# Feed-forward products of a float32 encoder layer: the up product as seven block products of eight, the down product run product by product

### What does this kernel compute?

```python
def rmsnorm(x, g):
    return x * lax.rsqrt(jnp.mean(x * x, axis=-1, keepdims=True) + EPS) * g

def layer(x, ...):
    ...                                  # two attention branches, gates
    x = x + mixed @ w_out                # 768x1024 @ 1024x1024
    h = rmsnorm(x, g_mlp)
    u = jnp.square(jax.nn.relu(h @ w_up))    # 768x1024 @ 1024x4096
    return x + u @ w_down                    # 768x4096 @ 4096x1024
# and a last rmsnorm with g_final
```

### What was edited?

The up product of a step becomes seven block products over a two by two split of w_up (256 columns by 512 rows) and of the turned activations (512 rows by 384 tokens): per product two outputs of four row chunks, 168 matmuls of 384 columns in a step. The sums of the activation blocks (T1 to T4) are made once, before step 0; those of the weight blocks (S1 to S4) in every step, on DVE, beside the four sums for w_down that were there. All weights of a step are now fourteen operands of 128x1024, cut by ACT into four shared high buffers and by POOL into their low parts. ACT copies partial products out of the banks, DVE adds them, ACT does relu and square. The down product runs product by product over its three row tiles, with six banks for X and Y. S1 and S2 of the next step stand in DVE's program between the adds of the second product, S3 and S4 behind those of the third and the fourth. Buffers in SBUF are placed by hand. The core of the diff:

```diff
+UP = [("A11", "B11", "A", True), ("A12", "B21", "E", True), ("S2", "T2", "A", False), ("S1", "T1", "C", True),
+      ("S3", "T3", "A", False), ("S4", "B22", "C", False), ("A22", "T4", "A", False)]
+DOWN = [("B11", "X", True), ("T1", "Y", True), ("T2", "X", False), ("T3", "X", False), ("T4", "X", False),
+        ("B21", "Z", True), ("B22", "Y", False)]
-DOWN_ORDER = [(r, n) for n in range(7) for r in range(2)] + [(2, n) for n in range(7)]
+DOWN_ORDER = [(r, n) for n in range(7) for r in range(3)]
+W_HI_SLOT = [0, 1, 2, 3, 0, 1, 2, 3, 0, 1, 2, 0, 1, 2]
...
+            # gpsimd
+            def cut_w(i, m):
+                home = W_HOMES[m]
+                pool.wait_ge(w_cut, i * W_COUNT + m + 1)
...
+                pool.tensor_tensor(w_lo[home][:, :], w_raw[home][:, :], w_hi[W_HI_SLOT[m]][:, :].bitcast(F32),
+                                   ALU.subtract).then_inc(w_ready, 1)
...
+            def half_step(i):
+                for m in (6, 7, 8, 9, 10):
+                    cut_w(i, m)
+                cut_u(i, U_A22)
+                cut_u(i, U_A12)
+                cut_w(i, 11)
+                cut_u(i, U_S4)
+                cut_w(i, 12)
+                cut_w(i, 13)
...
+            with pool.Fori(1, MLP_STEPS) as i:
+                cut_w(i, 0)
+                cut_w(i, 1)
+                cut_w(i, 2)
+                cut_w(i, 3)
+                cut_u(i, U_A11)
+                cut_w(i, 4)
+                cut_w(i, 5)
+                half_step(i)
...
+            # tensor
+            def up(i, n, first=False):
+                w, b, which, start = UP[n]
+                home, hi = W_HOMES[n], W_HI_SLOT[n]
+                pe.wait_ge(w_ready, i * W_COUNT + n + 1)
+                for c in range(2):
...
+                    for k in range(4):
+                        pe.matmul(out, whi[:, k, cols], a_hi[b][:, k, :], start=start and k == 0, stop=False,
+                                  skip_group_check=True)
+                        pe.matmul(out, whi[:, k, cols], a_lo[b][:, k, :], start=False, stop=False, skip_group_check=True)
+                        last = pe.matmul(out, wlo[:, k, cols], a_hi[b][:, k, :], start=False, stop=k == 3,
+                                         skip_group_check=True)
+                    last.then_inc(up_done, 1)
+            def down(i, r, n, first=False):
...
+                if n in (2, 3, 4):
+                    pe.wait_ge(added, i * DOWN_COUNT + down_at(r, n - 1 if n > 2 else 0))
...
             with pe.Fori(1, MLP_STEPS) as i:
-                for v in range(8):
-                    up(i, v)
-                pe.wait_ge(added, i * 24)
-                all_down(i)
+                for n in range(7):
+                    up(i, n)
+                for r, n in DOWN_ORDER:
+                    down(i, r, n)
...
+            # scalar
+            def up_half(i):
+                keep(i, 0, 0)
+                keep(i, 0, 1)
+                square(i, 0)
+                square(i, 1)
+                cut_own(i, 4)
+                keep(i, 2, 0)
+                keep(i, 2, 1)
+                cut_u(i, U_A11)
+                cut_own(i, 5)
...
+            def down_half(i):
+                cut_own(i, 9)
+                cut_own(i, 10)
+                cut_u(i, U_A22)
...
+            # vector
+            def down_half(i, more=True):
+                add_down(i, 0, 0)
+                add_down(i, 1, 0)
+                sum_u(i, 5)
+                cut_u(i, U_S2)
+                add_down(i, 2, 0)
+                cut_u(i, U_S3)
+                add_down(i, 0, 1)
+                add_down(i, 1, 1)
+                if more:
+                    sum_w(i + 1, "S1")
+                    sum_w(i + 1, "S2")
+                add_down(i, 2, 1)
+                for r in range(3):
+                    add_down(i, r, 2)
+                if more:
+                    sum_w(i + 1, "S3")
+                for r in range(3):
+                    add_down(i, r, 3)
+                if more:
+                    sum_w(i + 1, "S4")
+                for r in range(3):
+                    add_down(i, r, 4)
```

More of the change, by code:

```diff
@@ L55 @@
 STATS = STAT_A + B_GROUPS * STAT_B
[L58 to L67, removed]
@@ L82 @@
[L82 to L99, removed]
+RING_SHIFT = 4
+U_A11, U_S1, U_S2, U_S3, U_A22, U_A12, U_S4 = range(7)
+U_LO_AT = [U_S4, U_S1, U_S2, U_S3, U_A22, U_A12, U_S4]
@@ new lines @@
+ADDS = [(0, 0), (1, 1), (0, 1), (1, 1), (1, 0), (0, 0), (0, 1)]
+DOWN_ORDER = [(r, n) for n in range(7) for r in range(3)]
+UP_COUNT, DOWN_COUNT = 2 * len(UP), len(DOWN_ORDER)
+W_NAMES = [w for w, _, _, _ in UP] + [w for w, _, _ in DOWN]
+W_COUNT = len(W_NAMES)
+W_HOME = {w: w for w in W_NAMES} | {"S3": "A21", "T3": "B12"}
+W_HOMES = [W_HOME[w] for w in W_NAMES]
+W_HI_SLOT = [0, 1, 2, 3, 0, 1, 2, 3, 0, 1, 2, 0, 1, 2]
+W_SUMS = ["S1", "S2", "S3", "S4", "T1", "T2", "T3", "T4"]
+W_LOADED = ["A11", "A12", "A21", "A22", "B11", "B12", "B21", "B22"]
@@ L102, in weight_blocks, with down_at, down_end @@
+ACTS = ["B11", "B21", "T1", "T2", "T3", "T4", "B22"]
+def down_at(r, n):
+    return DOWN_ORDER.index((r, n)) + 1
+def down_end(n):
+    return max(down_at(r, n) for r in range(3))
+FINISHED = [(3, down_at(0, 4)), (4, down_at(1, 4)), (5, down_at(2, 4)), (0, down_at(0, 6)), (1, down_at(1, 6)),
+            (2, down_at(2, 6))]
+OUTPUT_AT = {(1, 5): 0, (2, 5): 1, (0, 6): 2, (1, 6): 3}
 def weight_blocks():
@@ L466, in build @@
         q_scale = sb(ctx, "q_scale", [P, STAT_A])
+        XN_AT = (nc.sbuf_base + 31) // 32 * 32
+        xn2 = placed(XN_AT, "xn2", [P, 2, D])
+        for j in range(3):
+            u_raw.append(placed(XN_AT + j * U_BLOCK, f"u_raw{4 + j}", [P, 2, HALF]))
+            u_lo.append(placed(XN_AT + j * U_BLOCK, f"u_lo{4 + j}", [P, 2, HALF], F32R))
+        rope_qc = sb(ctx, "rope_qc", [P, PROMPT_TILES, HD])
+        rope_qs = sb(ctx, "rope_qs", [P, PROMPT_TILES, HD])
+        rope_kc = sb(ctx, "rope_kc", [P, PROMPT_TILES, HD])
+        rope_ks = sb(ctx, "rope_ks", [P, PROMPT_TILES, HD])
+        x_rms_row = sb(ctx, "x_rms_row", [P, TOK])
+        band_mask = sb(ctx, "band_mask", [P, 3 * P])
+        class_mask = sb(ctx, "class_mask", [P, 3, 8])
+        rope_b = sb(ctx, "rope_b", [P, 10, 2, 16])
+        neg_max = sb(ctx, "neg_max", [P, STATS])
+        den = sb(ctx, "den", [P, STATS])
+        MAIN_AT = (nc.sbuf_base + 31) // 32 * 32
+        X2_AT = MAIN_AT + 7 * A_BLOCK
+        UP_AT = X2_AT + TILES * D * 4
         main = ExitStack()
@@ L631, in build @@
         x2_landed = [sem(f"x2_landed{i}") for i in range(TILES)]
+        gain_fin_in = sem("gain_fin_in")
+        w_landed = {w: sem(f"w_landed_{w}") for w in W_LOADED}
+        w_summed = sem("w_summed")
+        w_cut = sem("w_cut")
+        w_ready = sem("w_ready")
+        raw_kept = sem("raw_kept")
+        t_summed = sem("t_summed")
+        t_cut = sem("t_cut")
+        t_ready_pool = sem("t_ready_pool")
+        t_ready_dve = sem("t_ready_dve")
+        up_done = sem("up_done")
+        up_kept = sem("up_kept")
+        up_added = sem("up_added")
         relu_done = sem("relu_done")
@@ L646, in build, with slot_of @@
         assert N_UNITS % 2 == 0 and len(units) % 2 == 0
-        FIRST_SLOT = N_CHUNKS % RING
         assert RING == 2 * KC
+        def slot_of(n):
+            return (n + RING_SHIFT) % RING
+        assert [slot_of(plan.start["wo0"] + k) for k in range(KC)] == list(range(KC))
         def free_of(sems, n):
@@ L712, in build, with w_view, wait_used, wait_summed @@
         mix_order = [s[1] for s in steps if s[0] == "mix_hi"]
[L714 to L727, removed]
+        up_bank = {"A": score_ps, "E": out_ps, "C": unit_ps}
+        down_bank = {"X": [out_ps[0], out_ps[1], turn_ps[0]], "Y": [turn_ps[1], unit_ps[0], unit_ps[1]],
+                     "Z": [score_ps[0], score_ps[1], score_ps[0]]}
+        turn_hi_base = len(plan.split_no)
+        hi_no = {s: j for j, s in enumerate(s for s in steps if s[0] == "turn2" and s[1] < 3)}
+        def w_view(tensor, m):
+            return tensor[:, :].rearrange("p (k c) -> p k c", c=2 * P if m < 7 else COLS)
+        def wait_used(eng, i, m):
+            if m < 7:
+                eng.wait_ge(up_done, i * UP_COUNT + 2 * (m + 1))
+            else:
+                eng.wait_ge(down_done, i * DOWN_COUNT + down_end(m - 7))
+        def wait_summed(eng, i, name):
+            eng.wait_ge(w_summed, i * 8 + (W_SUMS.index(name) + 1))
+        def wait_landed(eng, i, name):
+            eng.wait_ge(w_landed[name], i * 16 + 16)
         block = ctx.enter_context(nc.Block())
@@ L786, in _, with load_w @@
[L786 to L790, removed]
+            def load_w(i, name):
+                k, j = int(name[1]) - 1, int(name[2]) - 1
+                if name[0] == "A":
+                    src = w_up[j * 4 * P:(j + 1) * 4 * P, bass.ds(i * COLS + k * 2 * P, 2 * P)]
+                    dst = w_view(w_raw[name], 0)
+                else:
```

(158 more changed lines are left out.)

493 lines of the change are left out of this document (253 added, 240 removed).

### Where does the old version spend its time?

The page is one execution under the profiler, slowest core; times in us unless marked ns, Lnnn a source line. Parts: engine busy times, 40 slices in busy tenths (PEclk is TensorE's granted clock), DMA queues, the critical chain, the costliest instruction groups (busy, mean ns, idle before and its releaser), DMA issues.

```text
span 1110.7 us, 16639 instructions
## 1 busy us (share of the span) xinstructions
PE 1091.0 (98%) x6138; PEld 973.7 (88%) x6138; DVE 617.8 (56%) x1042; ACT 443.8 (40%) x873; POOL 449.0 (40%) x270
## 2 busy tenths in 40 slices
PE   7999999999999999999999999999999999999997
PEld 6877788888889999999788989899998989898995
DVE  6456544545553345124425866757575756657577
ACT  6626555555655312133225523334241424334323
POOL 4412011020112314143722757557373747557360
PEclk9999999999999999999999999999999999999999
DMA  9520110202020302032422031222222031222202
GB/s 302 180 62 15 30 48 1 78 1 77 1 72 8 101 16 95 1 96 76 189 76 75 2 104 50 76 76 76 76 74 77 1 111 40 77 74 76 76 0 113
DMA packets 46325, 77.09 MB, mean 69 GB/s; under 512 B 6721, under 2 KB 17345, under 8 KB 46273
## 3 DMA queue, kind: packets, MB, share of 16 engines
q1 hardware_dynamic: 43904, 72.09, 19.7%
q10 hardware_dynamic: 2368, 4.30, 1.0%
HBM read 73.17 MB, written 3.19 MB: 69 GB/s over the span
## 4 chain that ended last, share of the span: by engine, by line
PE 95%; DVE 3%; ACT 1%; issue 1%; DMA 0%; SPq 0%; DVEq 0%; ACTq 0%
PE unit_ps L867 13%; PE unit_ps L868 12%; PE unit_ps L869 12%; PE score_ps L869 8%; PE score_ps L868 8%; PE score_ps L867 8%; PE out_ps L1011 3%; PE unit_ps L1054 3%; PE unit_ps L1052 3%; PE unit_ps L1053 3%; PE turn_ps L987 3%; PE turn_ps L1052 2%; PE turn_ps L1053 2%; PE turn_ps L1054 2%; PE out_ps L1054 2%; PE out_ps L1052 2%
## 5 line engine op out<-in xcount | busy, mean ns | idle before, releaser
L816 POOL TENSOR_TENSOR ring_lo<-ring_whole,ring_hi 128x512 fp32r<-128x512 f32 x172 | 226.1, 1345 | 400.6 <-ACT ring_hi L1151 400.6
L867 PE MATMUL score_ps<-act_hi,ring_hi 128*128 128x384 f32 x512 | 171.3, 335 | 0.0
L868 PE MATMUL score_ps<-act_lo,ring_hi 128*128 128x384 f32 x512 | 171.1, 334 | 0.0
L869 PE MATMUL score_ps<-act_hi,ring_lo 128*128 128x384 f32 x512 | 171.1, 334 | 0.0
L867 PE MATMUL unit_ps<-ring_hi,act_hi 128*128 128x512 f32 x336 | 144.0, 428 | 1.4 <-DVE act_lo L1856 1.4
L868 PE MATMUL unit_ps<-ring_lo,act_hi 128*128 128x512 f32 x336 | 132.1, 393 | 0.0
L869 PE MATMUL unit_ps<-ring_hi,act_lo 128*128 128x512 f32 x336 | 132.0, 393 | 0.0
L835 POOL TENSOR_TENSOR ring_lo<-ring_whole,ring_hi 128x1024 fp32r<-128x1024 f32 x32 | 79.0, 2479 | 120.1 <-DVE tx_raw L1564 120.1
L1151 ACT ACTIVATE ring_hi<-ring_whole 128x512 fp32r<-128x512 f32 x172 | 103.1, 626 | 30.3 <-DMA ring_whole<-in_w_in 11.9
L867 PEld LDWEIGHTS score_ps<-act_hi,ring_hi 128*128 128x128 f32 x512 | 96.1, 188 | 0.3
L868 PEld LDWEIGHTS score_ps<-act_lo,ring_hi 128*128 128x128 f32 x512 | 96.1, 188 | 0.3
(11 more groups left out here) (244 smaller groups left out, 2151.2 us busy)
## 6 DMA issues: line engine op xcount, KB each, us to landing
ring_whole<-in_w_up SPq DMA_DIRECT2D x64, 256.0 KB, 4.4
ring_whole<-in_w_down SPq DMA_DIRECT2D x64, 256.0 KB, 2.9
ring_whole<-in_w_in SPq DMA_DIRECT2D x48, 256.0 KB, 4.5
ring_whole<-in_w_in SPq DMA_DIRECT2D x64, 128.0 KB, 2.8
ring_whole<-in_w_out SPq DMA_DIRECT2D x16, 256.0 KB, 3.8
xT<-in_x_turned SPq DMA_DIRECT2D x16, 192.0 KB, 4.0
x_in<-in_x_prompt SPq DMA_DIRECT2D x4, 512.0 KB, 8.0
ring_whole<-in_w_a_out SPq DMA_DIRECT2D x16, 128.0 KB, 3.0
```

The lines of the kernel that those rows point to most:

```text
L816: pool.tensor_tensor(ring_lo[:, slot, :], ring_whole[:, slot, :], ring_hi[:, slot, :].bitcast(F32), ALU.subtract).then_inc(lo_cut, 1)
L867: pe.matmul(out, sta[0], mov[0], start=first, stop=False)
L868: pe.matmul(out, sta[0], mov[1], start=False, stop=False)
L869: return pe.matmul(out, sta[1], mov[0], start=False, stop=last)
```

### What were the times without the change?

| what | value |
|---|---|
| time, median of 3 (lowest to highest) | 1113.26 us (1112.84 to 1113.77) |
| profiled execution, its own span | 1110.7 us |
| PE busy | 1091.0 us (98%) |
| DVE / ACT / POOL busy | 617.8 / 443.8 / 449.0 us (56 / 40 / 40%) |
| chain that ended last | PE 95%, DVE 3%, ACT 1%, issue 1% |
| granted TensorE clock | 0.999 of full speed |
| longest wait of PE in the list of waits | 5.7 us, once, for ACT at the beginning |

### What happened to the run time?

New time over old: 1.0426, so slower.

The kernel after takes 1161.03 us (median; 1159.49 to 1162.23) against 1113.25 us before: ratio 1.0426, 95% interval 1.0411 to 1.0441. It is 48 us slower. The forecast was slower, with 1138 us and a range from 1103 to 1158 us; the time lies 3 us above that range.

The account below looks back on a forecast made before the run. The prediction took PE to bound the kernel: 33.3 us gained, against about 14 (fifth up product), 35 (fourth down product), 5 elsewhere and 4 at the start, 25 us more: 1138 us, range 1103 to 1158.

Parts of the forecast that it names:

- fewer up matmuls: Up product: 24 of 192 matmuls dropped per step at 0.173 us each, 4.2 us a step, 33.3 us gained over 8 steps.
- wait before the fifth up product: Up phase: the operand's low part stands on POOL behind u's first block; about 2 us PE idle, about 14 us summed.
- wait before the fourth down product, with the slow matmuls behind it: Down phase: needed adds stand on DVE behind S1 and S2; 3 to 6 us, 35 us summed; slow matmuls not mentioned.
- late cuts of POOL elsewhere: Remaining places in the steps: about a microsecond a step for POOL's late cuts, 5 us summed.
- the start: Before the third up product of the start: sums of activations must be ready after only two products, 4 us lost.
- the end: After the last matmul: the prediction gave no term for it.
- The strongest other way: DVE wins turns over POOL, adds come in time, only the fifth up wait remains: about 1098 us; chance of faster 0.23.

### Why was the prediction right in direction and 23 us short?

The main cause of the slowdown: in the down phase of a step DVE now also makes the four sums of weight blocks (S1 to S4) for the next step, and POOL has more low parts to cut there. DVE's work with both inputs in SBUF and POOL's cuts exclude each other, so PE waits there for one or the other. With the four sums of steps 1 to 7 left out the kernel took 1123.99 us in place of 1161.03, and a down phase 30.4 us in place of 35.4.

The prediction's terms, each against what the runs and traces gave (the measured side is of profiled executions; that of the kernel after is 1.2 us above its median):

| term | predicted, us | measured, us | from |
|---|---|---|---|
| fewer up matmuls | -33.3 | -30.5 | an unhindered up phase is 29.48 us, before 33.29: 8 times 3.81 |
| wait before the fifth up product | +14 | +11.9 | 31.18 - 29.48, 7 times |
| wait before the fourth down product, with the slow matmuls behind it | +35 | +37.7 | down phases with and without the sums of weights: 6 times 5.06, and 37.98 - 30.68 in step 0 |
| late cuts of POOL elsewhere | +5 | +11.2 | down phases without these sums, against before: 30.38 - 29.02 six times, 1.6 and 1.4 in steps 0 and 7; 0.8 to 1.1 us of each are waits for POOL, the rest was not looked for |
| the start | +4 | +18 | 5.1 us later start; up phase of step 0 44.3 us, not 35.2 - 3.8 |
| the end | 0 | +1.4 | from the last matmul's start to the end, 9.2 us against 7.8 |
| sum | +25 | +49.6 | span: +49.6 |

**The start was the term that was mis-sized, 4 us against 18.** It accounts for 14 of the 25 us that were missing; late cuts of POOL, 5 us against 11, for another 6. The prediction looked at one chain, the sums of activations on their way to the third up product. But the first up product already begins 5.1 us later. Of this 1.4 us are there before the feed-forward part begins, and 2.3 us are two waits of PE for DVE's work on the turned activations; the rest was not looked for. The up phase of step 0 then takes 12.9 us more than 35.2 - 3.8: PE waits 1.1 us for ACT, 6.1 us before the third product and 2.7 us before the sixth, and 24 matmuls start about 0.32 us apart in place of 0.175, 3.3 us. The 6.1 us come from ACT's order (start, duration):

```profile
616.99 4.40 ACT L1312 ACTIVATE a_hi_T<-a_raw_T 128x1024 fp32r<-128x1024 f32 x5
621.30 1.47 ACT L1312 ACTIVATE a_hi_B<-a_raw_B 128x1536 fp32r<-128x1536 f32 x1
622.67 1.47 ACT L1312 ACTIVATE a_hi_T<-a_raw_T 128x1536 fp32r<-128x1536 f32 x1
624.04 0.85 ACT L1289 ACTIVATE kept<-score_ps 128x384 f32<-128x384 f32 x2
```

The copy that the third product waits for stands behind seven cuts of activations and starts only at 624.04. The 2.7 us come from DVE, in step 0:

```profile
628.89 3.43 DVE L1726 TENSOR_TENSOR raw_T<-raw_B 128x1024 f32<-128x1024 f32 x1
632.43 1.23 DVE L1730 TENSOR_TENSOR raw_T<-raw_B,raw_T 128x1024 f32<-128x1024 f32 x1
633.58 3.44 DVE L1732 TENSOR_TENSOR raw_B<-raw_B 128x1024 f32<-128x1024 f32 x1
636.94 4.50 DVE L1736 TENSOR_TENSOR raw_T<-raw_B,raw_T 128x1024 f32<-128x1024 f32 x1
641.37 1.01 DVE L1747 TENSOR_TENSOR u_raw<-score_ps,u_raw 128x384 f32<-128x384 f32 x2
```

Three of the four sums for w_down take 3.4 to 4.5 us, against 1.23 us for the one that began while POOL stood idle, and the adds for the sixth product stand behind them. With ACT's copy moved forward (in the run with the sums of weights of later steps left out and POOL's cut for the fifth up product moved forward as well) the wait before the third product shrank to 3.2 us, now for POOL, and the one before the sixth grew to 6.7 us. How much of the start would go with less work for DVE there was not tried.

**The mechanism of the down phase was right.** The prediction read from two cuts of DVE, 0.95 us alone and 2.60 us beside POOL's, that one waits for the other, counted some 57 us of exclusive work in a step of 58.5 us of matmuls, and named two places that would be late: the low part for the fifth up product, which stood on POOL behind a later operand, and the adds for the fourth down product, which stood on DVE behind S1 and S2. In the trace after, S2 takes 2.72 us beside POOL's cuts; held free of POOL it took 1.22 us. The Trainium skill, "SBUF — State Buffer", section "Who interferes with whom", says that a DVE instruction with two SBUF inputs contends with a GpSimd instruction that reads SBUF and that the loser blocks for the whole instruction. The runs agree, and the adds with one input in PSUM, 0.68 us beside POOL, agree with its other half.

Counted per step this work just fitted; counted per phase it did not. At what each takes undisturbed in these traces (DVE 1.22, 0.95 or 0.55 us by size, POOL 2.40 or 1.85 us), a down phase of steps 2 to 4 now holds 10.7 us of DVE's two-input work and 22.4 us of POOL's cuts, 33.1 us together, where PE needed 29.0 us before the change; an up phase holds 24.6 us for 29.5 us of PE. Without the sums of weights the down phase holds 28.2 us. These sums are estimates from the rows. Before the change DVE's sums stood in the up phase: 33.2 us of such work in 33.3 us of PE, and PE waited nowhere there.

**Naming a place was not naming the cause.** The prediction tied the loss to S1 and S2 standing ahead of the third product's adds. Moving all four sums behind the adds brought only 2.7 us: the wait before the fourth product went, and waits of 1.6, 0.7 and 2.0 us for POOL and DVE came. Neither of the two orders tried for this phase helped by more than that; with less work in it the waits went.

**The clock was not in the prediction at all.** Behind the gaps of 3.6 us PE's granted clock fell to half, that is from the 2.4 GHz level to the 1.2 GHz level: 0.53 in the stretch from 804 to 810 us, with matmuls 0.43 us apart in place of 0.23. With extra matmuls in the gap the clock stayed at 1.00 and a step took 1.6 us less, though the wait for DVE's add was as long. In steps 1 to 6 the waits of 3.6 us cost that on top. It hid in the term for the fourth down product, since the waits themselves came out at the low end of the predicted 3 to 6 us; that this term came so near, 35 us against 37.7, is in part luck. The Trainium skill, "TensorE: Matmul & The Clock Gate", section "What's actually happening", says that the gate follows how busy PE has been recently. The run with the extra matmuls agrees.

**The strongest other way did not happen.** About 1098 us was the time if DVE won its turns over POOL and the adds came in time. When POOL was held back while DVE made S1 and S2, which freed S2 but not S1, the kernel took 1164.45 us. With the sums left out altogether, so that the adds had none of them ahead, it still took 1123.99 us.

**The gain is real but smaller than the matmuls dropped.** With the sums of weights of steps 1 to 7 left out, POOL's cut for the fifth up product moved forward, and ACT's copies in step 0 moved forward, a step was 2.4 us shorter than before the change. The start took all of it back: 1113.84 us against 1113.79. That run leaves out sums that the layer needs; it shows what the steps would cost, not a kernel to use.

### What carries over to other kernels?

Before trading matmuls for sums and cuts, add up per phase, not per step, what DVE does with two SBUF inputs and what POOL does, as one engine's time, and set the sum against PE's time in that phase. Here 33.1 us in a phase of 29.0 us cost 6.4 us, and reordering inside that phase only moved the wait; 24.6 us in a phase of 29.5 us left one wait, and moving one cut ahead of another there removed it and brought 16.2 us. So reorder where the sum leaves room; where it does not, leave out or move work. Adds with one input in PSUM did not slow down beside POOL; putting more of the sums there was not tried. Price each remaining gap of PE with the slow matmuls behind it, and price the one-time preparation as carefully as the loop: here the start was over a third of the loss.

### What did the runs show of the hardware that was not expected?

After a gap of 3.6 us some 7 to 13 matmuls ran at half clock, and it was not the same number in every step: down phases of 34.9 and 35.9 us alternate. After shorter gaps it happened too, in part of the steps: behind the wait of 2.1 us left when POOL was held back, seven or eight matmuls ran 0.2 us longer each in four of six steps, and only the first was longer in the other two. There the down phases were 36.0 us in all six steps all the same, since in those two steps PE waited 2.9 us in place of 1.3 us for POOL's next cut. After the lone gap of 1.4 us before the fifth up product only the first matmul was longer.

The 384-column matmuls of an unhindered new up phase start 0.1755 us apart (29.48 us for 168), those of the old one 0.1734 us (33.29 us for 192). Over 168 matmuls that is 0.35 us a step. The reason was not looked for.
